# Letting repeated experts select for themselves, and reordering the last norm, in a one-layer MoE trunk

### What is the reference?

```python
def expert_block(xk, e):                      # xk: the tokens that chose expert e
    gu = xk @ w1[e] + b1[e]                   # 1024 -> 2 x 1024
    g, u = minimum(gu[:, :F], 7), clip(gu[:, F:], -7, 7)
    act = (u + 1) * (g * sigmoid(1.702 * g))
    return act @ w2[e] + b2[e]                # 1024 -> 1024
x = x + g2 * sum over a token's experts of (gate * expert_block)
out = x * rsqrt(mean(x * x) + 1e-5) * final_norm_g
```

### What was edited?

The first repeat is no longer selected and gathered within the loop: every repeat does so itself, behind the last accumulation. The column that the loop's last item selects stays empty. Repeats have forms for 32 or 128 tokens instead of 64 or 128. In the last norm, ScalarE squares a tile as soon as that tile is accumulated, an early square root of a constant stands ahead of the squares, and the tiles are scaled by two engines: tile 0 by ScalarE, from a product with the gain that VectorE forms meanwhile, tile 1 by VectorE.

```diff
@@ -156,6 +156,7 @@
         ssq = sb("ssq", [P, TT])
         fin = sb("fin", [P, TT])
         frstd = sb("frstd", [P, TT])
+        fgain = hT[:, 0:4, :].rearrange("p k s -> p (k s)")
         first = sb("first", [P, E])
         order = sb("order", [P, EXTRA])
         orderw = sb("orderw", [P, EXTRA])
@@ -202,6 +203,7 @@
             ("g_clamped", "sigmoid_ready", "act_ready", "act_turned", "actT_ready"))
         y_ready, sc_done, acc_done, u_clamped, mid_act = (sem(n) for n in
             ("y_ready", "scattered", "accumulated", "u_clamped", "glu_product"))
+        s_fin2, s_gain = sem("final_scaled_1"), sem("gain_applied")
         s_xcol, x_sel, s_seq = sem("extra_columns"), sem("extra_selected"), sem("sequence_ready")
         s_sum, s_ssq, s_fr, s_fin, s_ff = sem("sum_ready"), sem("sumsq_ready"), sem("final_root"), sem("final_scaled"), sem("final_rstd")
 
@@ -223,6 +225,7 @@
                     for j in range(UNROLL + 2)]
 
         SIZES = [(MIDDLE, WIDE), (SMALL, MIDDLE)]
+        REST = (SMALL, WIDE)
         TOPS = E // 2 - 1
         LATE = TOPS // 2
 
@@ -302,7 +305,7 @@
                     e = sp.value_load(eidx[0:1, bass.ds(i, 1)], min_val=0, max_val=E - 1)
                     expert(i + E, e)
             for t in range(TT):
-                sp.wait_ge(s_fin, t + 1)
+                sp.wait_ge(s_fin if t == 0 else s_fin2, 1)
                 sp.dma_start(out[0, t * P:(t + 1) * P, :], acc[:, t, :]).then_inc(s_out, 16)
             sp.wait_ge(s_out, 16 * TT)
 
@@ -553,19 +556,22 @@
             with a.If(more > 0):
                 with a.Fori(0, more) as i:
                     xw = a.value_load(xwide[0:1, bass.ds(i, 1)], min_val=0, max_val=1)
-                    with a.If(i > 0):
-                        oT_out(i + (E + 1), 0)
-                        either(a, xw, SIZES[0], lambda m: xg_out(i + (E + 1), 0, m))
-                    either(a, xw, SIZES[0], lambda m: sigmoids(i * 2 + 2 * E, m))
-                    either(a, xw, SIZES[0], lambda m: actT_out(i * 2 + 2 * E, m))
-
+                    oT_out(i + (E + 2), 0)
+                    either(a, xw, REST, lambda m: xg_out(i + (E + 2), 0, m))
+                    either(a, xw, REST, lambda m: sigmoids(i * 2 + 2 * E, m))
+                    either(a, xw, REST, lambda m: actT_out(i * 2 + 2 * E, m))
+
+            a.activation(fin[:, 0:1], eps[:, :], ACT.Sqrt).then_inc(s_fr, 1)
             for t in range(TT):
-                a.wait_ge(s_sum, 1)
+                a.wait_ge(acc_done, more * 2 + (2 * E + 2 + t))
                 a.activation(ring[:, t, 0:D], acc[:, t, :], ACT.Square, accum_out=ssq[:, t:t + 1]).then_inc(s_ssq, 1)
-            for t in range(TT):
                 a.wait_ge(s_ssq, t + 1)
+                a.wait_ge(s_fr, t + 1)
                 a.activation(fin[:, t:t + 1], ssq[:, t:t + 1], ACT.Sqrt, scale=1.0 / D,
                              bias=eps[:, 0:1]).then_inc(s_fr, 1)
+            a.wait_ge(s_ff, 1)
+            a.wait_ge(s_gain, 1)
+            a.activation(acc[:, 0, :], fgain, ACT.Copy, scale=frstd[:, 0:1]).then_inc(s_fin, 1)
 
 
         @block.vector
@@ -809,7 +815,7 @@
             step(v.scalar_tensor_tensor(out=key[:, :], in0=counts, scalar=float(E), in1=tie[:, :],
                                         op0=ALU.mult, op1=ALU.add))
             step(v.tensor_scalar(over[:, :], counts, float(WIDE), None, ALU.is_gt))
-            step(v.tensor_scalar(over2[:, :], counts, float(WIDE + MIDDLE), None, ALU.is_gt))
+            step(v.tensor_scalar(over2[:, :], counts, float(WIDE + SMALL), None, ALU.is_gt))
             rest_of(2)
             rest_of(3)
             v.wait_ge(s_tab, 1)
@@ -930,8 +936,7 @@
                 step(v.tensor_scalar(wide[:, where], ranked[:, ranks], E * (most_rows + 1) - 0.5, None, ALU.is_gt))
                 step(v.tensor_scalar(seq[:, where], ranked_e[:, ranks], 1.0, None, ALU.add))
                 step(v.tensor_copy(nexte[0:1, slice(where.start - 1, E, where.step)], ranked_e[0:1, ranks]))
-            link(v.tensor_reduce(most[:, :], over2[:, :], AX.X, ALU.add))
-            v.tensor_scalar(wide[:, E + 1:E + 2], most[:, :], 0.0, None, ALU.is_gt).then_inc(s_seq, 1)
+            v.tensor_copy(most[:, :], eps[:, :]).then_inc(s_seq, 1)
             link(v.tensor_reduce(extra_n[:, :], over[:, :], AX.X, ALU.add))
             v.tensor_copy(extras[:, :], extra_n[:, :]).then_inc(s_seq, 1)
 
@@ -952,9 +957,6 @@
                 step(v.tensor_scalar(slot[:, :, E + 1:E + 2], slot[:, :, bass.ds(e + 1, 1)], float(-WIDE), None, ALU.add))
                 v.tensor_copy(bsel[:, E + 1:E + 2], bsel[:, bass.ds(e + 1, 1)]).then_inc(s_xcol, 1)
 
-            e0 = v.value_load(eidx[0:1, 0:1], min_val=0, max_val=E)
-            prepare_extra(e0)
-            v.wait_ge(s_xcol, 1)
 
             take_b2()
             v.wait_ge(dve, n[0])
@@ -986,11 +988,12 @@
                         v.wait_ge(used, i * NCH + (CH_EXP + E * NCH + NCH))
                         y_out(m)
 
-                    with v.If(i > 0):
-                        prepare_extra(e)
-                        either(v, xw, SIZES[0], chosen)
-                    either(v, xw, SIZES[0], up_done)
-                    either(v, xw, SIZES[0], down_done)
+                    v.wait_ge(xg_done, i + (E + 1))
+                    v.wait_ge(oT_done, i + (E + 1))
+                    prepare_extra(e)
+                    either(v, xw, REST, chosen)
+                    either(v, xw, REST, up_done)
+                    either(v, xw, REST, down_done)
                     for t in range(TT):
                         accumulate(i * 2 + (2 * E + 2), e + 1, t)
                     v.wait_ge(acc_done, i * 2 + (2 * E + 5))
@@ -999,14 +1002,14 @@
             with v.Else():
                 v.wait_ge(acc_done, 2 * E + 3)
 
-            v.tensor_copy(frstd[:, 0:1], eps[:, :]).then_inc(s_sum, 1)
             v.wait_ge(s_fng, 16)
+            v.tensor_tensor(fgain, acc[:, 0, :], fng, ALU.mult).then_inc(s_gain, 1)
             for t in range(TT):
-                v.wait_ge(s_fr, t + 1)
+                v.wait_ge(s_fr, t + 2)
                 v.reciprocal(frstd[:, t:t + 1], fin[:, t:t + 1]).then_inc(s_ff, 1)
-                v.wait_ge(s_ff, t + 1)
-                v.scalar_tensor_tensor(out=acc[:, t, :], in0=acc[:, t, :], scalar=frstd[:, t:t + 1], in1=fng,
-                                       op0=ALU.mult, op1=ALU.mult).then_inc(s_fin, 1)
+            v.wait_ge(s_ff, TT)
+            v.scalar_tensor_tensor(out=acc[:, 1, :], in0=acc[:, 1, :], scalar=frstd[:, 1:2], in1=fng,
+                                   op0=ALU.mult, op1=ALU.mult).then_inc(s_fin2, 1)
 
 
         @block.tensor
@@ -1310,34 +1313,31 @@
                 for j in range(UNROLL):
                     item(it, j, ws)
             wl = pe.value_load(wide[0:1, E:E + 1], min_val=0, max_val=1)
+            more = pe.value_load(extras[0:1, 0:1], min_val=0, max_val=EXTRA)
             pe.wait_ge(y_ready, E + 1)
             pe.wait_ge(oT_ready, E + 1)
             pe.wait_ge(xg_ready, E + 1)
             pe.wait_ge(acc_done, 2 * E + 1)
             either(pe, wl, SIZES[1], lambda m: scatter(1, m))
-            more = pe.value_load(extras[0:1, 0:1], min_val=0, max_val=EXTRA)
             with pe.If(more > 0):
                 with pe.Fori(0, more) as i:
                     xw = pe.value_load(xwide[0:1, bass.ds(i, 1)], min_val=0, max_val=1)
-                    with pe.If(i > 0):
-                        pe.wait_ge(sel_ready, i * 5 + 5 * (E + 1))
-                        pe.wait_ge(acc_done, i * 2 + (2 * E + 3))
-                        turn_onehot(0)
-                        either(pe, xw, SIZES[0], lambda m: gather(0, m))
-                    pe.wait_ge(xg_ready, i + (E + 1))
+                    pe.wait_ge(sel_ready, i * 5 + 5 * (E + 2))
+                    pe.wait_ge(acc_done, i * 2 + (2 * E + 3))
+                    turn_onehot(0)
+                    either(pe, xw, REST, lambda m: gather(0, m))
+                    pe.wait_ge(xg_ready, i + (E + 2))
                     pe.wait_ge(y_ready, i + (E + 1))
 
                     def all_up(m):
                         up_bias(0, m)
                         up(i + E, 0, m, range(KT))
 
-                    either(pe, xw, SIZES[0], all_up)
-
-                    pe.wait_ge(acc_done, i * 2 + (2 * E + 3))
-                    either(pe, xw, SIZES[0], lambda m: down(i + E, i * 2 + 2 * E, m))
+                    either(pe, xw, REST, all_up)
+                    either(pe, xw, REST, lambda m: down(i + E, i * 2 + 2 * E, m))
                     pe.wait_ge(y_ready, i + (E + 2))
-                    pe.wait_ge(oT_ready, i + (E + 1))
-                    either(pe, xw, SIZES[0], lambda m: scatter(0, m))
+                    pe.wait_ge(oT_ready, i + (E + 2))
+                    either(pe, xw, REST, lambda m: scatter(0, m))
 
 
 # ---- launch: one core; inputs and outputs as the reference has them ----
```

### What does the profiler show before the change?

The page is one execution under the profiler, slowest core; times in us unless marked ns, Lnnn a source line. Parts: engine busy times, 40 slices in busy tenths (PEclk is TensorE's granted clock), DMA queues, the critical chain, the costliest instruction groups (busy, mean ns, idle before and its releaser), DMA issues.

```text
span 1221.5 us, 20933 instructions
## 1 busy us (share of the span) xinstructions
PE 1019.1 (83%) x7648; PEld 476.7 (39%) x7649; DVE 333.4 (27%) x876; ACT 165.4 (14%) x364; POOL 7.1 (1%) x19
## 2 busy tenths in 40 slices
PE   3899994988899989998999799988787777877774
PEld 2577472333444334433443344333233323332321
DVE  3344457222113211231123112222121212121213
ACT  2233433010101010101010101010101010101001
POOL 1000000000000000000000000000000000000000
PEclk9999996899999988999999889989798989898988
DMA  9962990899999999999999998999999999999992
GB/s 353 280 276 102 334 389 19 335 421 421 421 395 386 421 422 382 374 422 422 414 382 421 422 409 339 422 423 423 421 422 421 423 421 422 422 422 422 422 421 110
DMA packets 84813, 457.39 MB, mean 374 GB/s; under 512 B 9497, under 2 KB 30097, under 8 KB 30993
## 3 DMA queue, kind: packets, MB, share of 16 engines
q1 hardware_dynamic: 83184, 456.29, 92.6%
q10 hardware_dynamic: 1600, 0.71, 0.2%
HBM read 455.93 MB, written 1.05 MB: 374 GB/s over the span
## 4 chain that ended last, share of the span: by engine, by line
PE 64%; DMA 22%; issue 6%; DVE 5%; ACT 1%; ACTq 1%; SPq 0%; DVEq 0%
PE bank L1226 29%; DMA ring<-in_exp_w 21%; PE bank L1249 15%; PE bank L1098 5%; PE bank L1205 3%; PE bank L1080 2%; PE bank L1119 2%; PE bank L1046 2%; PE bank L1217 2%; DMA xg<-in_conf_dw_w 1%; PE bank L1236 1%; DVE scratch L877 1%; PE bank L1203 1%; PE bank L1193 1%; DVE act L887 1%
## 5 line engine op out<-in xcount | busy, mean ns | idle before, releaser
L1226 PE MATMUL bank<-ring,xg 128*32 128x256 f32 (+2 forms) x3136 | 452.4, 484 | 42.9 <-DMA ring<-in_exp_w 42.6
L1226 PEld LDWEIGHTS bank<-ring,xg 128*32 128x32 f32 (+2 forms) x3136 | 175.2, 130 | 309.7 <-issue 206.0
L1249 PE MATMUL bank<-ring,actT 128*32 128x512 f32 (+2 forms) x1056 | 224.0, 622 | 24.2 <-DMA ring<-in_exp_w 16.1
L525 ACT ACTIVATE act<-scratch 128x128 f32<-128x128 f32 (+2 forms) x66 | 25.8, 391 | 810.2 <-DVE scratch L877 808.8
L1249 PEld LDWEIGHTS bank<-ring,actT 128*32 128x32 f32 (+2 forms) x1056 | 77.3, 135 | 147.6 <-issue 114.5
L866 DVE SCALAR_TENSOR_TENSOR acc<-bank,gate,acc 128x512 f32<-128x512 f32 x136 | 93.0, 744 | 81.0 <-PE bank L1205 71.8
L877 DVE TENSOR_SCALAR scratch<-bank 128x128 f32<-128x128 f32 (+2 forms) x66 | 25.6, 388 | 306.0 <-PE bank L1226 306.0
L896 DVE TENSOR_TENSOR ysb<-bank,g2half 128x512 f32<-128x512 f32 x29 | 20.1, 692 | 226.2 <-PE bank L1249 226.2
L1193 PEld LDWEIGHTS bank<-onehot_bf,arena 128*128 128x128 bf16 x1584 | 54.4, 100 | 22.0 <-issue 22.0
L1217 PE MATMUL bank<-b1s,bias_of 96*32 96x256 bf16 (+2 forms) x196 | 25.5, 375 | 43.6 <-issue 43.6
L1098 PE MATMUL bank<-hT,ring 128*128 128x256 f32 x256 | 58.6, 389 | 3.7 <-DVE wcol L645 3.7
(11 more groups left out here) (214 smaller groups left out, 513.1 us busy)
## 6 DMA issues: line engine op xcount, KB each, us to landing
ring<-in_exp_w SPq DMA_DIRECT2D x396, 1024.0 KB, 22.3
ring<-in_ada_w SPq DMA_DIRECT2D x24, 1024.0 KB, 9.9
ring<-in_conf_pw_w SPq DMA_DIRECT2D x12, 1024.0 KB, 11.4
acc<-in_x SPq DMA_DIRECT2D x1, 1024.0 KB, 5.0
out<-acc SPq DMA_DIRECT2D x2, 512.0 KB, 2.6
g2full<-in_ada_b SPq DMA_DIRECT2D x1, 512.0 KB, 4.6
xT<-in_final_norm_g ACTq DMA_DIRECT2D x1, 512.0 KB, 3.9
b1f<-in_exp_b SPq DMA_DIRECT2D x1, 256.0 KB, 4.2
```

The costliest lines, as they stand in the source:

```text
L525: a.activation(act[:, h * c:(h + 1) * c], g_lim[h][:, 0:c], ACT.Sigmoid, scale=ALPHA).then_inc(sig_ready, 1)
L1226: ins = mm(up_to(m, n, r), xg[:, b, k, 0:m], wk[:, at:at + span(m)], start=False, stop=(k == KT - 1))
L1249: ins = mm(dst, actT[:, f % (2 * q), at:at + m], wk[:, f % 2 * D + r * H:f % 2 * D + (r + 1) * H], start=(f < sides), stop=(f >= KT - sides))
```

### How fast was the old version?

| what | value |
|---|---|
| median of 3 runs | 1222.03 us |
| profiled execution, its own time | 1223.35 us |
| its span in the trace | 1221.5 us |
| mean granted TensorE clock | 0.928 |
| PE, DVE, ACT busy | 1019.1, 333.4, 165.4 us |
| HBM read, mean rate over the span | 455.93 MB, 374 GB/s |
| transfers of expert weights in the chain that ended last | 21% of the span |

### What did the forecast say?

Weights' arrival was taken to bound the kernel up to the last expert, then a serial chain of TensorE, VectorE and ScalarE; +8 (repeat) - 4 (norm) - 1 (preparation), about 3 us slower, gave 1225.0 us, range 1220.0 to 1230.0.

### Faster or slower?

Change in run time: -0.6%.

With the change the kernel takes 1213.24 us, the median of 9 runs (1212.17 to 1218.88), against 1221.99 us before in 9 runs; the ratio is 0.994 with a 95% interval of 0.9923 to 0.9958. It is faster by 8.75 us, 5.1 to 9.4 by that interval. I had forecast 3 us slower. Five of the nine runs lie between 1212.17 and 1213.24 us and four between 1216.51 and 1218.88.

A forecast was written before the change was run, and what follows sets the result against it.

The forecast's parts named there:

- up and down stream as many columns as in the 64-token form, so that form saves only about 0.5 us: Repeat's up and down products: equal columns streamed, so the 32-token form saves only about 0.5 us, on the clamps.
- The delay by self-selection: Repeat after the last accumulation: entry, selection, transposes, gather and branches start the up product near 1189, 11 us late.
- The 5: Repeat's gather: transposes, 48 weight loads and their products cost about 5 us, at least 48 x 0.11.
- its term: Repeat, between gather and up product: the copies and two more branches take about 3 us.
- An almost free entry: Repeat's start: VectorE and ScalarE enter at almost no cost, gather ends by 1183, kernel takes 1219 us, faster.
- The up product was to gain back 2 us by a higher clock: Repeat's up product: gains back about 2 us; first pairs ran 0.86 us apart instead of 0.43, TensorE now comes from gather.
- The norm: Last norm: early squares, no table load and two engines for the scaling end it about 4 us earlier.
- The shorter preparation ahead of the loop: Ahead of the expert loop: the shorter preparation may give up to 1 us.
- The sum: Whole kernel: +8 - 4 - 1, about 3 us slower, 1225.0 us; slower by over 0.2% had chance 0.56.
- +8 for the repeat: Repeat: later up product, less what it gains back and the clamps' saving, sums to about 8 us later.
- The wider form for over 32 left tokens: Repeat: if the rest is over 32 tokens, the wide form adds about 4 us more.

### Why was the prediction wrong?

**The main cause.** The repeated expert is computed with 32-token products instead of 64-token ones, and that shortens its up product from 15.66 us to 8.51. The down product, 32 products of 512 columns in both forms, is busy for 4.2 us instead of 7.1. TensorE is then ahead of the weights, whose arrival sets the end: the output of the down product is formed 29.5 us after the loop's last scatter instead of 35.3. With this form alone the kernel took 1217.3 us, 4.9 less than before; with everything but this form it took 1223.99 against 1222.19 before, no gain at all (the whole change: 1213.24 against 1221.99). The second part of the gain is the new norm, which alone gave 1218.44 us, 3.75 less.

**The step that failed: "up and down stream as many columns as in the 64-token form, so that form saves only about 0.5 us".** This term of the sum, 0.5 us, measured 4.9 with the form alone, and the path that the forecast left to TensorE went over to the weights. The columns of the up product are indeed the same: 64 products of 512 columns before, 128 of 256 after. But they do not take the same time. The groups of the up product in the repeat, before and after (busy us and mean ns stand behind the count):

```profile
L1226 PE MATMUL bank<-ring,xg 128*64 128x512 f32 x64 | 15.7, 653 | 0.0
```

```profile
L1229 PE MATMUL bank<-ring,xg 128*32 128x256 f32 x128 | 8.5, 432 | 0.0
```

The array is used as columns of 64 in one case (128*64) and of 32 in the other (128*32), and the kernel places the products side by side: the outputs of two fill the 128 rows of a bank in the first, of four in the second. Each product has its weight load, and these show the pace. Here are two groups of them before and two after, all in stretches with a granted clock of 0.50:

```profile
1179.83 0.24 PEld L1226 LDWEIGHTS bank<-ring,xg 128*64 128x64 f32 x2 [0.62 <-issue]
1180.68 0.24 PEld L1226 LDWEIGHTS bank<-ring,xg 128*64 128x64 f32 x2 [0.62 <-issue]
```

```profile
1186.35 0.18 PEld L1229 LDWEIGHTS bank<-ring,xg 128*32 128x32 f32 x4 [0.24 <-issue]
1186.78 0.18 PEld L1229 LDWEIGHTS bank<-ring,xg 128*32 128x32 f32 x4 [0.24 <-issue]
```

Two products of 512 columns start every 0.85 us before, four of 256 every 0.43 after: the same 1024 columns in half the time at the same clock. Over the whole up product it is 8.51 us against 15.66, at mean granted clocks of 0.83 and 0.89. The Trainium skill says under "TensorEngine Tiling (Array Packing)", Tiling Modes, that 128x64 makes two independent tiles and 128x32 makes four. By that rule equal columns would take half the time at best, and the trace agrees.

The pace could have been read before the change, from the groups of the loop's last two items by form:

```profile
L1226 PE MATMUL bank<-ring,xg 128*64 128x512 f32 x48 | 10.5, 594 | 0.0
L1226 PE MATMUL bank<-ring,xg 128*32 128x256 f32 x128 | 10.3, 447 | 5.8 <-DMA ring<-in_exp_w 5.8
```

There 48 products of the 64-token form, six eighths of an expert, are busy for 10.5 us, and all 128 of a 32-token expert for 10.3, with 5.8 us of waiting for weights beside it. The clock hides part of the difference: it was 1.00 in the first of these and 0.84 on the mean from 1141 to 1162 us, where the 128 lie. The forecast counted columns and used no busy time.

**The delay by self-selection: right in kind, too large, and off the path.** I put the up product 11 us later; it came 4.6 us later. VectorE needed 0.70 us to enter the code of the repeat, not 4, the selection 1.3, not 2 to 3, and transposes and gather together 2 us, not 5. The 5 rested on 48 weight loads of 0.11 us one after the other, but they overlap: the trace of before had 96 of them busy for 3.6 us, so 48 for 1.8. Only TensorE's way from the gather to the first bias product was longer than its term, 4.35 us of idle time against about 3. An almost free entry had been named as the sign against the forecast, with 1219 us. It did not decide the time: with the 64-token form put back VectorE entered in 0.70 us too, and the kernel took 1223.99. In the 64-token form that delay is real: those 1223.99 us are 5.5 above the kernel that has only the new norm. In the profiled execution 1.9 us of the difference stand in the down product, which ran at a lower granted clock. In the 32-token form it costs nothing. The kernel that has this form and still selects within the loop starts its up product 4.5 us earlier and forms the output of the down product at 29.7 us after the last scatter, against 29.5: both wait for the last weights. (That kernel leaves half of the repeated expert's down product out of the output, but has as many products, scatters and accumulations.) TensorE before was slower than the weights at this place, and in both kernels with the short form it is faster.

**The up product was to gain back 2 us by a higher clock: 0.7 was seen.** With the 64-token form behind its own gather it took 14.97 us against 15.66, at mean granted clocks of 0.93 and 0.89. The granted clock had fallen while TensorE idled behind the last scatter; it was 0.50, the level of 1.2 GHz, during the gather and in the idle time behind it, and the up product began there again: 0.54 in its first 2.3 us, 0.50 in the first 3.5 us before.

**The norm: right in size.** I put the end of the last scaling at 4 us earlier. From the output of the down product to the last scaling it went from 12.8 to 8.3 us; 1.1 of the 4.5, which the forecast did not have, was given back behind it, where the two output transfers now leave at once (3.1 us to the end of the span before, 4.2 after). Measured alone it is 3.75 us.

**The shorter preparation ahead of the loop: small.** From the copy of the logits to the first scatter of the loop it went from 30.25 to 29.61 us, 0.6 less. No run measured it alone. The two other parts leave about 0.1 us of the measured time for it, far inside their intervals, so its worth is not shown.

**The sum.** I had +8 for the repeat, where the path gave -5.8 in the traces and the form alone -4.9 in the times. The wider form for over 32 left tokens was not taken: the trace shows 32-token products.

### What carries over to other kernels?

For small products, ask how many of them the shape of the array lets run beside each other, and not only how many columns they stream: here four products of 256 columns took half the time of two of 512 at the same clock. A pace is read where the engine does not wait for its weights. When work is moved to a later place, first look for what else ends last there: a delay is free as long as the weights still come later, and becomes a cost as soon as they do not. Here some 4.5 us of delay cost nothing with the 32-token form, and selecting late cost 5.5 us with the slower one, of which a lower clock may have made up to 1.9. At the serial end of this kernel, an early table load, squares tile by tile and two engines for the scaling saved 4.5 us together, less 1.1 behind the last scaling, where the transfers leave together; no run separates the three.

### What was not expected of the hardware?

- VectorE entered the repeat's code in 0.70 us in the changed kernel. TensorE lost 5.86 us there before; in the changed kernel it lost 4.35 us between the gather and the first bias product, 2.82 us with the 64-token form there. The Trainium skill ("Runtime: NRT & Kernel Launch", Instruction fetch mechanics) says that a taken branch to code outside the window already fetched has to wait for that code. The idle times lie where branches lie, but no run here separates that from other causes.
- The down product of the 64-token form took 7.09 us before and with the new norm alone, at a granted clock of 1.00, and 9.00 us in the changed kernel with this form put back, with 0.66 in the 5 us around its start and 1.00 behind them. In all three TensorE had been busy for 0.85 us or less in the 3.6 to 3.8 us ahead of it, at a clock of 1.00; why the clock fell in one of them stays open.
- Two output transfers issued together took 3.1 us from issue to landing (median), against 2.6 us before, when the second tile was ready 1.4 us after the first.
